# A two-block transformer on one core: the start and the end of its expert loop, and its normalisation chains, put in another order

## The chip, the cores and the metric

The kernel runs on one core of a Trainium2 chip. The metric is the device time of one execution in microseconds (us), and lower is better. Engines are named as in the profile: PE does the matrix products, DVE and ACT the elementwise work, SP issues the DMAs.

## The reference, cut to what matters

Two blocks, one after the other, on 256 tokens of 1024 features in float32. The first is a convolution mixer, cross attention to a memory of 256 rows, and a mixture of experts. The second has two layers: hybrid attention and a gated feed-forward, then retention and a gated feed-forward.

```
logits = hf @ router_w + router_b
top_logits, top_idx = top_k(logits, 4)            # 4 of 32 experts for each token
gates = softmax(top_logits)
...
def step(acc, blk):                               # for each block of rows of one expert
    tok, g, e = blk
    act = clamped_swiglu(h_pad[tok] @ w_gu[e] + b_gu[e])      # 1024 -> 2048 -> 1024
    return acc.at[tok].add((act @ w_down[e] + b_down[e]) * g)
x = layer_norm(ALPHA * x + ff, ln3_g, ln3_b)
for layer in range(2):                            # the second block
    h = modulate(rms_norm(x, g1), shift_m, scale_m);  x = x + gate_m * mixer(h)
    h = modulate(rms_norm(x, g2), shift_f, scale_f);  x = x + gate_f * swiglu(h)
return rms_norm(x, final_norm)
```

The weights of each expert are 8 MB of gate/up and 4 MB of down projection, and every expert is read.

## The kernel before, in words

All engines run one long program each, with semaphores between them. The queue of DMAs is SP's alone: it issues loads in the order in which its program is written, and a load that must wait for its buffer holds up all behind it.

**Weights.** Six ring buffers of 2 MB. Outside the expert loop, buffers 0 to 3 hold weight tiles in turn (`plan.tiles`, buffer `n % 4`). The dense products are done in three passes on split numbers: ACT copies a half tile (a "unit") into `w_high` (L1329), DVE subtracts it from the tile into `ring_low` (L1861), and PE takes `w_high`, `ring_low` and the split activations `x_high`, `x_low`. There are three `w_high` buffers, so the copy of unit u waits for the products of unit u - 3. `w_high` 0 and 1 lie in ring buffer 4, and `x_high`, `x_low` in ring buffer 5.

**The expert loop.** Experts take buffers 0 to 3 for their four gate/up tiles (`gu_ring`) and 4 and 5 for the two down tiles (`down_ring`). SP's loop, iteration e, loads the gate/up tiles of expert e + 2 and the down tiles of expert e + 1, each as soon as PE has taken the tile that lies in the buffer (`m_tile`, shown as expert_taken). PE's loop does the gate/up of expert e + 1 (L977) with the gathering of the next expert's rows (L958) between its tiles, the down projection of e (L1004), the turning of e + 1's result (L987), and the scatter of e (L1014). The first two and the last two experts are peeled off.

**Before the loop.** The cross attention's output product (tiles of `w_xo`) ends in a residual, a normalisation and a turn of the result (`turn_2`, L778). Products for the modulation of the second block (`ada_product`, L809, `ada_reduce`, L817) are slipped in between. Then come the router's logits (L940), the top four on DVE, the ranks (L947 to L951, released by DVE's mask), the gather of the first expert's rows (L958) and its gate/up.

**The residual chains.** After the last expert the sum is normalised with `ln3`; later, before each attention or feed-forward, the sum is scaled by its root mean square (h0 after the experts, h1 after attention, h2 after the first feed-forward, h3 after retention). Such a chain runs for each token half i: residual on DVE (`add_gated`), squares with a sum on ACT (`sum_squares`, L1375, L1377), root on ACT (`rms_root`, L1386), inverse and a diagonal matrix on DVE (`scale_diag`, L1961), turn by that matrix on PE (L776), four evacuations on ACT and four on DVE (`turn_out`, L1398, L1968), split on ACT and DVE (`split_high`, L1339, `split_low`). Then the next block's first product starts (L732, as soon as three of four split pieces are there). `gate_rows(n)` (L785) spreads a row of gates with two PE products, and ACT copies it out (`gate_row_in`, L1416).

Of the kernel before, what the change touches and what calls it, by code (L numbers as in the profile page):

```python
# [26 lines left out]
P = 128  # L27
D = 1024
# [136 lines left out]
def build_program(nc, a, consts1, consts2, decay, params, rows, out):  # L165
    with ExitStack() as ctx:
# [220 lines left out]

        def at(t):
            return ring[t.slot]
# [54 lines left out]
        actT = cut(e0 + 3584, 512).rearrange("p (c j) -> p c j", c=DC)  # L444
        y_s, GT = cut(e0 + 4096, 512), cut(e0 + 4608, 256)
# [5 lines left out]
        bdown = cv_pad[:, :, :].rearrange("p c t -> p (c t)")[:, RH * T:RH * T + D]  # L451
        r1 = r0 + 1792
# [97 lines left out]
        s_attn = split("attn", attn, x_high[:, :, :], x_low[:, :, :])  # L550
# [53 lines left out]
        def _(sp):  # L604
# [15 lines left out]

            load_tile(plan.tiles[0])
# [6 lines left out]
            for t in plan.tiles[4:N1]:  # L628
                if t.n == xv[1].units[0].tile.n:
                    sp.wait_ge(sem("mixed"), 12)  # L630
                    sp.dma_start(rows_1, rows[:, 0:2 * D]).then_inc(sem("rows_in"), 16)
                if t.n == xo[1].units[0].tile.n:
# [5 lines left out]
            def gu_tile(e, k):  # L638
                src = a["w_gu"][0][e, 2 * P * k:2 * P * (k + 1), :]
                sp.dma_start(gu_ring[k], src.rearrange("(p k) n -> p k n", p=P)).then_inc(mloaded[k], 16)  # L640

            def down_tile(e, k):
                src = a["w_down"][0][e, 4 * P * k:4 * P * (k + 1), :]
                sp.dma_start(down_ring[k], src.rearrange("(p k) n -> p k n", p=P)).then_inc(mloaded[4 + k], 16)


            final = {n % RING: n for n in range(N1)}
            for k in sorted(final, key=final.get) + list(range(RING, ERING)):
                if final.get(k) == xo[0].units[0].tile.n:
# [4 lines left out]
                if k < RING:  # L654

                    for name, value in plan.tiles[final[k]].freed:
                        sp.wait_ge(sem(name), value)
                else:
                    sp.wait_ge(sem("mm_done"), PRODUCTS1)
                if k < RING:  # L660
                    gu_tile(0, k)
                else:
                    down_tile(0, k - RING)
            sp.wait_ge(sem("h_tok"), 2)
            sp.dma_start(rows_3, rows[:, 4 * D:6 * D]).then_inc(sem("rows_in"), 16)
            sp.dma_start(c2[:, 0:NC2], consts2).then_inc(sem("c2_in"), 16)
            sp.dma_start(dec, decay.rearrange("p (h t) -> p h t", h=RH)).then_inc(sem("c2_in"), 16)
            sp.wait_ge(sem("rounds_ready"), 1)
            n = sp.value_load(nrounds[0:1, 0:1], min_val=1, max_val=T // CAP)
            for k in range(RING):  # L670
                sp.wait_ge(m_tile[k], 1)
                gu_tile(1, k)
            rest = sp.value_load(nrounds[0:1, 1:2], min_val=NEXP - 2, max_val=T // CAP * NEXP - 2)
            with sp.Fori(0, rest) as e:
                for k in range(RING):
                    sp.wait_ge(m_tile[k], e + 2)
                    gu_tile((e + 2) % NEXP, k)
# [3 lines left out]
            for k in range(2):  # L681
                sp.wait_ge(m_tile[RING + k], rest + 1)
                down_tile(NEXP - 1, k)
            for t in plan.tiles[N1:]:
                if t.n < N1 + RING:

                    sp.wait_ge(m_tile[t.slot], n * NEXP)
# [13 lines left out]
        def _(pe):  # L701
# [232 lines left out]
            ada_reduce(10)  # L934
            ada_product(11)
            wait_evac_all(pe, [turn_2])
            pe.wait_ge(sem("router_in"), 32)
            for i in range(TT):
# [3 lines left out]
            mm.then_inc(sem("r_logits"), 1)  # L942
            ada_reduce(11)
# [9 lines left out]
            def gather(it):  # L953

                pe.wait_ge(sem("m_sel"), it + 1)
                for i in range(TT):
                    for o in range(2):
# [11 lines left out]
            def expert_gate_up(it, tiles):  # L969
# [1705 lines left out]
```

## Time and profile before

| | us |
|---|---|
| three runs | 2258.53, 2261.11, 2263.92 (median 2261.11) |
| the profiled execution | 2261.26 |
| its span on the core | 2259.5 |
| PE busy | 2097.5 |
| DVE busy | 1028.2 |
| ACT busy | 689.1 |
| DMA, bytes read | 650.40 MB, 288 GB/s over the span |

The span is the time from the first to the last instruction of the profiled execution; 1.8 us lie around it. A busy share is a mean over stages with quite different limits, so a change in one stage is read from that stage.

### The profile page before, as it was taken

To read this page: it belongs to the slowest core of one execution; us is meant where nothing else is said; L and a number is where in the kernel's file an instruction comes from. 1 tells how busy PE (TensorE), PEld (TensorE's weight loads), DVE (VectorE), ACT (ScalarE), POOL (GpSimd) and SP (SyncE) were. 2 spreads that over 40 slices of the span, in tenths; PEclk is the share of its full clock that TensorE was granted. 3 is DMA by queue.
4 is the path that set the end of the run, shared out by engine and by line. 5 is a ranking of instruction groups with operands and counts; after the bars stand their busy time and mean duration, and the time that the engine had idled before them with its cause. 6 is when DMAs were issued, how large, how long until landed. Compare 5 with 4: busy or idle time off the path is not lost.

```text
span 2259.5 us, 30417 instructions
## 1 busy us (share of the span) xinstructions
PE 2097.5 (93%) x12502; PEld 1410.3 (62%) x12502; DVE 1028.2 (46%) x1605; ACT 689.1 (30%) x887; POOL 0.6 (0%) x6
## 2 busy tenths in 40 slices
PE   7999998999999999999999998699799989998998
PEld 7999986853333333333333333486599879888996
DVE  5998856342222222222222222564355546465554
ACT  4434554411111111111111111363443344544333
POOL 0000000000000000000000000000000000000000
PEclk9999998989999999999999999799899999999999
DMA  9555567589999999999999999467735545353552
GB/s 316 178 193 185 199 222 279 208 334 412 429 428 429 429 428 429 429 428 429 428 428 429 428 428 398 182 221 260 250 124 187 177 159 187 130 187 121 179 186 84
DMA packets 181929, 652.77 MB, mean 289 GB/s; under 512 B 6704, under 2 KB 70192, under 8 KB 156880
## 3 DMA queue, kind: packets, MB, share of 16 engines
q1 hardware_dynamic: 181840, 651.47, 73.6%
q8 instruction: 70, 1.15, 0.2%
q14 instruction: 19, 0.16, 0.0%
HBM read 650.40 MB, written 1.05 MB: 288 GB/s over the span
## 4 chain that ended last, share of the span: by engine, by line
PE 63%; DMA 31%; DVE 3%; ACT 2%; issue 1%; SPq 0%; DVEq 0%; ACTq 0%
PE bank L741 30%; DMA ring<-w_down 29%; PE bank L762 13%; PE pair L1004 6%; PE bank L977 4%; PE bank L776 1%; PE bank L809 1%; PE pair L809 1%; PE bank L732 1%; PE pair L958 1%; ACT w_high L1329 1%; DVE ring_low L1861 0%; DMA ring<-w_xv 0%; DMA ring<-att_w_o 0%; PE bank L817 0%
## 5 line engine op out<-in xcount | busy, mean ns | idle before, releaser
L1861 DVE TENSOR_TENSOR ring_low<-ring,w_high 128x2048 fp32r<-128x2048 f32 x180 | 407.4, 2267 | 279.4 <-ACT w_high L1329 277.9
L741 PE MATMUL bank<-x_high,w_high 128*128 128x256 f32 x1760 | 502.4, 285 | 17.0 <-DVE ring_low L1861 16.8
L741 PE MATMUL bank<-x_high,ring_low 128*128 128x256 f32 x1760 | 499.0, 284 | 0.0
L741 PE MATMUL bank<-x_low,w_high 128*128 128x256 f32 x1760 | 499.0, 284 | 0.0
L977 PE MATMUL bank<-ring,arena 128*64 128x512 f32 x2048 | 459.1, 597 | 17.7 <-DMA ring<-w_gu 17.1
L1329 ACT ACTIVATE w_high<-ring 128x2048 fp32r<-128x2048 f32 x180 | 340.0, 1892 | 287.4 <-PE bank L762 119.5
L741 PEld LDWEIGHTS bank<-x_high,w_high 128*128 128x128 f32 x1760 | 338.7, 192 | 21.6 <-issue 21.0
L977 PEld LDWEIGHTS bank<-ring,arena 128*64 128x64 f32 x2048 | 142.4, 137 | 324.3 <-issue 268.4
L2271 DVE TENSOR_TENSOR arena<-bank,par 128x512 f32<-128x512 f32 x64 | 44.0, 687 | 649.5 <-PE bank L987 649.5
L741 PEld LDWEIGHTS bank<-x_low,w_high 128*128 128x128 f32 x1760 | 338.7, 192 | 1.0 <-issue 1.0
L741 PEld LDWEIGHTS bank<-x_high,ring_low 128*128 128x128 f32 x1760 | 338.6, 192 | 0.0
L1004 PE MATMUL pair<-ring,arena 128*64 128x512 f32 x1024 | 235.0, 603 | 43.8 <-DMA ring<-w_down 43.8
L762 PE MATMUL bank<-w_high,arena_r 128*128 128x512 f32 x608 | 189.6, 391 | 0.0
L1004 PEld LDWEIGHTS pair<-ring,arena 128*64 128x64 f32 x1024 | 70.7, 138 | 187.3 <-issue 187.3
L762 PEld LDWEIGHTS bank<-w_high,arena_r 128*128 128x128 f32 x608 | 114.2, 188 | 26.8 <-issue 2.4
L762 PE MATMUL bank<-ring_low,arena_r 128*128 128x512 f32 x304 | 118.4, 390 | 0.0
L1599 ACT ACTIVATE arena<-bank 128x512 f32<-128x512 f32 x64 | 34.7, 595 | 230.0 <-PE bank L977 230.0
L1910 DVE SCALAR_TENSOR_TENSOR arena<-a_pad,par,arena 128x256 f32<-128x256 f32 x240 | 98.4, 481 | 0.3
L1614 ACT ACTIVATE arena<-pair 128x512 f32<-128x512 f32 x32 | 19.1, 597 | 240.8 <-PE pair L1004 240.8
L1588 ACT ACTIVATE arena<-pair 128x512 f32<-128x512 f32 x32 | 19.1, 597 | 240.6 <-PE pair L958 240.6
L2289 DVE TENSOR_TENSOR arena<-arena,pair 128x512 f32<-128x512 f32 x124 | 76.7, 680 | 0.0
L762 PE MATMUL bank<-w_high,x_high 128*128 128x512 f32 x160 | 64.6, 404 | 0.4 <-DVE x_low L1868 0.4
(306 smaller groups left out, 1885.6 us busy)
## 6 DMA issues: line engine op xcount, KB each, us to landing
ring<-w_gu SPq DMA_DIRECT2D x128, 2048.0 KB, 24.9
ring<-w_down SPq DMA_DIRECT2D x64, 2048.0 KB, 25.4
ring<-ada_w SPq DMA_DIRECT2D x24, 2048.0 KB, 9.2
ring<-ffn_w_gate_up SPq DMA_DIRECT2D x44, 1024.0 KB, 7.6
ring<-ret_w_in SPq DMA_DIRECT2D x12, 2048.0 KB, 7.9
ring<-w_in SPq DMA_DIRECT2D x10, 2048.0 KB, 7.8
ring<-w_in SPq DMA_DIRECT2D x16, 1024.0 KB, 10.2
ring<-ffn_w_down SPq DMA_DIRECT2D x8, 2048.0 KB, 7.7
```

What stands on the lines that cost most here:

```text
L732: pe.matmul(acc_bank[:, 0:T], w[:, k, 0:P], xs[:, k, :], start=k + n == 0 and arrival == "x_high", stop=k == b.kc - 1 and arrival == "x_sp ...
L741: mm = pe.matmul(acc_bank[:, ch * T:(ch + 1) * T], w[:, k, ch * P:(ch + 1) * P], xs[:, kk, :], start=kk + ch + n == 0, stop=kk == b.kc - 1 ...
L762: mm = pe.matmul(acc_bank[:, :], xs[:, kk, i * P:(i + 1) * P], w[:, k, :], start=kk + n == 0, stop=kk == b.kc - 1 and n == 2)
L809: mm = pe.matmul(ada_bank(i)[o:o + 32, :], silu_c[:, k:k + 32], at(ada[i])[:, k, :], start=k < 4, stop=k >= 4)
L977: mm = pe.matmul(bank[b][64 * o:64 * o + 64, :], xgT[:, k // 4, k % 4, :], gu_ring[t][:, j, D * o + 512 * b:D * o + 512 * b + 512], start= ...
L1004: mm = pe.matmul(bank[7][64 * o:64 * o + 64, :], actT[:, k, :], down_ring[t][:, j, 512 * o:512 * o + 512], start=k == 0, stop=k == DC - 1)
L1329: nc.scalar.activation(high_part(u), raw_part(u), ACT.Copy).then_inc(sem("w_high"), 1)
L1599: nc.scalar.activation(gu_s[b], bank[b][:, :], ACT.Copy).then_inc(sem("m_gus"), 1)
L1861: V.tensor_tensor(low_part(u), raw_part(u), high_part(u).bitcast(F32), ALU.subtract).then_inc(sem("w_low"), 1)
L1910: V.scalar_tensor_tensor(out=conv[:, c, :], in0=a_pad[:, c, tap:tap + T], scalar=pc("conv_a_w", tap * DC + c), in1=conv[:, c, :], op0=ALU. ...
L2271: V.tensor_tensor(tv, bank[2 + b][:, :].rearrange("p (c j) -> p c j", c=8), bias, ALU.add).then_inc(sem("m_vec"), 1)
L2289: V.tensor_tensor(acc[:, i, f], acc[:, i, f], bank[4 + q][:, :], ALU.add).then_inc(sem("m_acc"), 1)
```

## The change

It has five parts.

1. Loads before the loop. The constants of the second block (`consts2`, `decay`) are loaded after the tiles of `w_xq` and no longer behind the router. The first expert's second down tile is loaded behind the second tile of `w_xo`; for that the split of the attention output goes to the arena, which frees ring buffer 5. The rows of `ln3` are no longer loaded as 1 MB spread over 128 partitions: two rows of 4 KB are loaded, and PE spreads them with four products against ones (`spread_row`), which ACT copies out (`row_in`).
2. First expert. Its gate/up tiles go to the buffers in the order in which these come free (`first_slots`, which is 1, 2, 3, 0), and the second expert's loads are issued in the same order of buffers, each with the tile that belongs to its buffer.
3. Router. The logits come directly behind `turn_2`, ahead of `ada_reduce(10)` and `ada_product(11)`; the gather takes the first token half before the second half of `h_tok` is there; DVE writes the second half's addition behind the selection.
4. Last expert. Its down tiles go to gate/up buffers (`last_slots`: 0 and 3), the second in two DMAs; its gates are turned early; its activations have a buffer of their own, its result a bank of its own (`down_last`). The down projection of the expert before it is done in two parts, around the turning of the last one's halves.
5. Chains. In h0 the first token half is accumulated, measured and normalised before the second; its squares come right behind. In h1 to h3 the squares of the first feature half are taken earlier (`first_squares`), and both halves' roots and diagonals come before the evacuations. ACT's copies ahead of `gate_row_in(2)` go as far as the last unit of `ro[0]`, not to the second of `ro[1]`.

The diff, cut to its core:

```diff
+        last_slots = [plan.tiles[N1 + RING - 1 - k].slot for k in range(2)]
...
+        last_of = {plan.tiles[n].slot: n for n in range(N1)}
+        first_slots = sorted(last_of, key=last_of.get)
...
-        s_attn = split("attn", attn, x_high[:, :, :], x_low[:, :, :])
+        s_attn = split("attn", attn, split_big(2), split_big(3))
...
+                if t.n == xo[1].units[0].tile.n:
+                    sp.wait_ge(sem("mm_done"), xq[1].units[1].done)
+                    down_tile(0, 1)
...
-            for k in range(RING):
+            for k in first_slots:
                 sp.wait_ge(m_tile[k], 1)
-                gu_tile(1, k)
+                gu_tile(1, k, k)
...
-            for k in range(2):
-                sp.wait_ge(m_tile[RING + k], rest + 1)
-                down_tile(NEXP - 1, k)
+            for k, slot in enumerate(last_slots):
+                sp.wait_ge(m_tile[slot], rest + 2)
+                part = 4 - 2 * k
+                sp.dma_start(last_ring[k][:, 0:part, :], down_rows(NEXP - 1, k)[:, 0:part, :]).then_inc(mloaded[slot], 16)
+            sp.dma_start(last_ring[1][:, 2:4, :], down_rows(NEXP - 1, 1)[:, 2:4, :]).then_inc(sem("last_rows"), 16)
...
             take_expert(rest + 1, False)
-            finish_expert(rest)
+            turn_gates(rest)
+            down_proj(rest, (0,))
             turn_halves(rest + 1)
+            down_proj(rest, (1,))
             scatter(rest)
+            turn_gates(rest + 1, bank[0])
+            down_last(rest + 1)
             pe.wait_ge(sem("m_acc"), rest * 4 + 8)
-            finish_expert(rest + 1)
             scatter(rest + 1)
...
+            def first_squares(blocks):
+
+                high_until(ahead(blocks[0].groups[1]))
+                ready_roots()
+                for i in range(TT):
+                    sum_squares(i, 0)
...
-            high_until(units_of(ro[1])[1])
+            high_until(units_of(ro[0])[-1])
             gate_row_in(2)
+            first_squares(ro)
             high_until(units_of(gate_up[1][0])[1])
...
                 def then(i):
+                    scale_diag(t, i)
                     if i:
                         turn_out(t, 0)
-                    scale_diag(t, i)
-                    if i:
                         split_low(name, (0,))
```

SP's queue around the first expert, before the change. `ring0` to `ring5` are the weight buffers; expert_taken0 counts the tiles that PE has taken from buffer 0.

```order
L640 DMA ring1<-w_gu 128x4096 [waits mm_done]
L640 DMA ring2<-w_gu 128x4096 [waits mm_done]
L640 DMA ring3<-w_gu 128x4096 [waits ada_product]
L640 DMA ring0<-w_gu 128x4096 [waits ada_product]
...
L665 DMA arena<-rows 128x2048 [waits h_tok]
L666 DMA a_pad<-consts2 128x1408
L667 DMA cv_pad<-decay 128x1024
...
L640 DMA ring0<-w_gu 128x4096 [waits expert_taken0]
L640 DMA ring1<-w_gu 128x4096 [waits expert_taken1]
L640 DMA ring2<-w_gu 128x4096 [waits expert_taken2]
L640 DMA ring3<-w_gu 128x4096 [waits expert_taken3]
```

The same place of the same queue after the change:

```order
L631 DMA ring1<-w_gu 128x4096 [waits mm_done]
L631 DMA ring2<-w_gu 128x4096 [waits mm_done]
L637 DMA ring4<-w_down 128x4096 [waits mm_done]
L631 DMA ring3<-w_gu 128x4096 [waits ada_product]
L631 DMA ring0<-w_gu 128x4096 [waits ada_product]
L631 DMA ring1<-w_gu 128x4096 [waits expert_taken1,rounds_ready]
L631 DMA ring2<-w_gu 128x4096 [waits expert_taken2]
L631 DMA ring3<-w_gu 128x4096 [waits expert_taken3]
L631 DMA ring0<-w_gu 128x4096 [waits expert_taken0]
```

The rows and constants have left this place. Before, each tile of the first expert lay in the buffer of its own number; now its tile 0 lies in buffer 1 and its tile 3 in buffer 0. The second expert's tile 0, which belongs in buffer 0, is now the last of its four loads and waits for the first expert's tile 3.

ACT around the gate row of retention's output, before the change. The two evacuations L1416 take the row that PE spreads between the two output blocks `ro[0]` and `ro[1]`; the copies L1329 ahead of them are those of units of `ro[0]` and, the last two, of `ro[1]`.

```order
L1329 ACTIVATE w_high_53<-ring 128x2048
L1329 ACTIVATE w_high_54<-ring 128x2048
L1329 ACTIVATE w_high<-ring 128x2048
L1416 ACTIVATE arena<-pair 128x512 x2
L1329 ACTIVATE w_high_53<-ring 128x2048
L1329 ACTIVATE w_high_54<-ring 128x2048
```

And after the change (L1382 is the copy, L1477 the row, L1430 the squares):

```order
L1382 ACTIVATE w_high<-ring 128x2048
L1382 ACTIVATE w_high_53<-ring 128x2048
L1477 ACTIVATE arena<-pair 128x512 x2
L1382 ACTIVATE w_high_54<-ring 128x2048
L1382 ACTIVATE w_high<-ring 128x2048
L1444 ACT_TABLE_LOAD
L1444 ACTIVATE small<-eps 128x1
L1430 ACTIVATE arena,small<-arena 128x512
```

The two copies for the first two units of `ro[1]` have moved from ahead of the row to behind it, and the squares have come in behind them.

## Rows read from the trace of the kernel before

**Rows 1.** Stretches: length, busy time and count by engine, granted PE clock, DMA share, GB/s.
```profile
456.00:464.00 8.00, 8.00 (x39) 6.72 (x39) 1.28 (x3) 0.00 (x0) 0.00 (x0) 1.00 0.71 262
480.00:496.00 16.00, 12.18 (x40) 5.72 (x42) 8.36 (x40) 2.10 (x5) 0.00 (x0) 0.57 1.00 423
1400.00:1408.00 8.00, 6.17 (x28) 2.04 (x30) 0.00 (x0) 0.71 (x2) 0.00 (x0) 1.00 0.64 227
700.00:1000.00 300.00, 276.57 (x1288) 99.02 (x1290) 74.04 (x183) 39.38 (x81) 0.00 (x0) 1.00 1.01 429
```

**Rows 2.** PE in order of time, router to second expert: start, length, line, idle before.
```profile
472.10 1.05 PE L817 MATMUL pair<-rows,c 128*128 128x1 f32 x8
...
474.94 3.76 PE L940 MATMUL pair<-arena 128*128 128x32 f32 x32
...
481.84 0.64 PE L947 MATMUL pair<-arena,c 128*128 128x32 f32 x2 [2.28 <-DVE arena L2208]
...
491.89 8.44 PE L977 MATMUL bank<-ring,arena 128*64 128x512 f32 x32
500.26 1.98 PE L1034 MATMUL bank<-cv_pad,arena 32*128 32x512 f32 x4
...
503.94 7.04 PE L977 MATMUL bank<-ring,arena 128*64 128x512 f32 x32
...
515.51 7.09 PE L977 MATMUL bank<-ring,arena 128*64 128x512 f32 x32 [0.62 <-issue]
```

**Rows 3.** SP's DMA issues in order of time, second and third expert.
```profile
496.94 34.75 SPq L640 DMA_DIRECT2D ring<-w_gu  x8
```

**Rows 4.** PE and ACT in order of time, the last two experts.
```profile
1405.49 3.65 PE L1004 MATMUL pair<-ring,arena 128*64 128x512 f32 x16 [1.20 <-DMA ring<-w_down]
...
1417.87 0.66 PE L993 MATMUL pair<-c,arena 128*128 128x128 f32 x2 [5.65 <-DVE arena L2258]
1418.46 9.36 PE L1004 MATMUL pair<-ring,arena 128*64 128x512 f32 x32
1427.87 0.60 ACT L1614 ACTIVATE arena<-pair 128x512 f32<-128x512 f32 x1 [1.52 <-PE pair L1004]
1428.52 1.99 PE L1014 MATMUL pair<-arena 64*128 64x512 f32 x8 [0.70 <-ACT arena L1614]
```

**Rows 5.** DVE and PE in order of time, the chain h0.
```profile
1429.68 0.69 DVE L2311 TENSOR_TENSOR arena<-arena,pair 128x512 f32<-128x512 f32 x1 [1.01 <-PE pair L1014]
...
1441.64 3.75 PE L776 MATMUL bank<-c,arena 128*128 128x128 f32 x16 [11.14 <-issue]
...
1453.89 0.36 PE L732 MATMUL bank<-x_high,w_high 128*128 128x256 f32 x1 [0.70 <-ACT x_high L1339]
```

**Rows 6.** PE and ACT in order of time, chain h2, and PE in chain h3.
```profile
1837.40 2.05 PE L776 MATMUL bank<-c,arena 128*128 128x128 f32 x16 [3.12 <-DVE c L1961]
1840.20 1.33 ACT L1339 ACTIVATE x_high<-arena 128x512 fp32r<-128x512 f32 x2
1841.43 0.61 ACT L1377 ACTIVATE arena<-arena 128x512 f32<-128x512 f32 x1
1845.15 1.50 ACT L1398 ACTIVATE arena<-bank,mod,gscale 128x128 f32<-128x128 f32 x4 [2.69 <-PE bank L776]
1847.52 0.36 PE L732 MATMUL bank<-x_high,w_high 128*128 128x256 f32 x1 [0.88 <-ACT x_high L1339]
...
2050.04 2.05 PE L776 MATMUL bank<-c,arena 128*128 128x128 f32 x16 [1.77 <-DVE c L1961]
...
2060.16 0.55 PE L732 MATMUL bank<-x_high,w_high 128*128 128x256 f32 x1 [0.70 <-ACT x_high L1339]
```

**Rows 7.** PE, ACT and DVE in order of time, between retention's two output blocks.
```profile
2024.59 1.88 PE L785 MATMUL pair<-arena,ones 128*128 128x512 f32 x4
2027.00 1.91 ACT L1329 ACTIVATE w_high<-ring 128x2048 fp32r<-128x2048 f32 x1
2029.01 2.28 DVE L1861 TENSOR_TENSOR ring_low<-ring,w_high 128x2048 fp32r<-128x2048 f32 x1
```

More of the change, by code:

```diff
@@ L635, in _ @@
                 load_tile(t)
[L638 to L649, printed above, removed]
+                if t.n == xo[1].units[0].tile.n:
+                    sp.wait_ge(sem("mm_done"), xq[1].units[1].done)
+                    down_tile(0, 1)
+            for k, slot in enumerate(first_slots):
+                if last_of[slot] == xo[0].units[0].tile.n:
                     sp.wait_ge(sem("x_split"), s_attn[2])
@@ L933, in _, with logits @@
             turn(t_2)
[L934 to L938, printed above, removed]
+            def logits(i):
+                for g in turn_2.groups[2 * i:2 * i + 2]:
+                    wait_evac(pe, g)
                 for k in range(DC):
@@ L941, in _, with spread_row @@
                                    start=k == 0, stop=k == DC - 1)
-            mm.then_inc(sem("r_logits"), 1)
-            ada_reduce(11)
+                return mm
+            def spread_row(q):
+                if q >= 2:
+                    pe.wait_ge(sem("row3_in"), q - 1)
+                part = slice(64 * (q // 2), 64 * (q // 2) + 1)
+                pe.matmul(bank[2 + q % 2][:, :], ones[part, :], row_3[part, 512 * (q % 2):512 * (q % 2 + 1)], start=True,
+                          stop=True).then_inc(sem("row3_mm"), 1)
+            pe.wait_ge(sem("router_in"), 64)
+            logits(0)
+            logits(1).then_inc(sem("r_logits"), 1)
+            ada_reduce(10)
+            ada_product(11)
             pe.wait_ge(sem("r_mask"), 1)
@@ L952, in _, with gather @@
                       stop=True).then_inc(sem("r_pos"), 1)
-            def gather(it):
+            ada_reduce(11)
+            spread_row(0)
+            def gather(it, first=False):
                 pe.wait_ge(sem("m_sel"), it + 1)
                 for i in range(TT):
+                    if first:
+                        pe.wait_ge(sem("h_tok"), i + 1)
                     for o in range(2):
@@ L1006, in down_proj, with down_last @@
                     mm.then_inc(m_tile[RING + t], 1)
+            def down_last(e):
+                for t, s in enumerate(last_slots):
+                    pe.wait_ge(sem("m_act"), e * 2 + (1 + t))
+                    for j in range(4):
+                        if j == 0:
+                            pe.wait_ge(mloaded[s], (e + 2) * 16)
+                        elif t and j == 2:
+                            pe.wait_ge(sem("last_rows"), 16)
+                        k = 4 * t + j
+                        for o in range(2):
+                            mm = pe.matmul(bank[1][64 * o:64 * o + 64, :], last_actT[:, k, :],
+                                           last_ring[t][:, j, 512 * o:512 * o + 512], start=k == 0, stop=k == DC - 1)
+                    mm.then_inc(m_tile[s], 1)
             def scatter(e):
@@ L1768, in _ @@
             gate_row_in(0)
+            first_squares(ao)
             high_until(units_of(gate_up[0][0])[1])
             feed_forward(0)
+            first_squares(down[0])
             high_until(units_of(rq[0])[1])
-            ready_roots()
-            for i in range(TT):
-                sum_squares(i, 0)
             turn_rms(t_h[2], "h2")
```

174 lines of the change are left out of this document (102 added, 72 removed).

## The prediction, made before the changed kernel ran

> **What bounds the kernel now.** I read the stretches first, then PE's and SP's rows around both ends of the loop, then the residual chains. In the middle of the expert loop the DMA engines have no free time, at 429 GB/s, while PE is busy 277 of 300 us [rows 1]. There the time is bytes over rate, and only two things move the loop's end: when its steady stream of loads begins, and what follows the last landing. Before the loop PE and DVE wait for each other, and the DMA has room: in 456 to 464 one gate/up tile of 2.1 MB is all it moves [rows 1]. Behind the loop, PE is idle 5.65 us for the last expert's gates and then takes 9.36 us for a down projection of two tiles, one of which took 3.65 just before [rows 4]; the half of the clock is missing there. Then come four residual chains in which PE waits: 11.14 us ahead of h0's first turn [rows 5], 3.12 ahead of h2's, 1.77 ahead of h3's [rows 6].
>
> **Start of the loop: 1.3 us gained.** The logits move from 474.94 to where `ada_reduce(10)` stands, 472.10: 2.84 earlier [rows 2]. DVE needs 3.14 from their end to the mask (478.70 to 481.84), so the mask comes at 479.0, and the two moved ada items fill that wait until 478.7. The ranks also wait for ACT's copy of that product, 0.6 by the copy in [rows 4], so they start at 479.4, 2.4 earlier. From ranks to the first gate/up took 10.05, with PE half of the time at its lower level (0.57 over 480 to 496 [rows 1]). Now PE has hardly a gap from the logits on, so I take the higher level; the gather starts with one token half, and two of the four spread products, 0.99 each by the pair of like shape at 500.26 [rows 2], lie in waits. I make it 7.2: gate/up at 486.6. With the lower level it is 10.05 and one product, 490.5. The first expert then takes 19.1 as before (491.89 to 510.98): 1.4 less for its first two tiles at the higher level (8.44 against 7.04), one spread product and the small gate turn more. It ends at 505.7 instead of 510.98.
>
> PE could start the second expert 4.5 later (as from 510.98 to 515.51), at 510.2. But its tile 0 goes to buffer 0, which holds the first expert's last tile and is now loaded last. Buffer 3 comes free a tile earlier, at 502.1. A tile alone takes up to 7 (the 456 to 464 stretch [rows 1]), one behind it 2.1 MB / 429 GB/s = 4.9. So tile 0 lands at 502.1 + 7 + 4.9 = 514.0, and PE starts at 514.2 instead of 515.51. The third expert's loads follow PE's taking of that tile (the eight issues from 496.94 to 531.7 [rows 3] hold the second and third expert's), and from there the stream is full in both kernels. So 5 us of gain on PE become 1.3 on the stream, and a new PE wait of 4 us appears. The 2.2 MB of rows and constants that leave this place win nothing by themselves: they passed while the stream waited for the same releases. Moved behind `w_xq` they and the early down tile lie in stretches like 456 to 464. Bounds: -3 (lower level, or PE's wait drops it) to +1.5.
>
> **End of the loop: 8.2 gained.** Now the halves of the last expert are turned in the 1.20 wait ahead of 1405.49 [rows 4], and the gates need no accumulation first. From 1409.14, the end of the last but one down projection: ACT's copy and handing over 0.7, scatter 1.99, gates 0.4, two down tiles of 3.65, again 0.7. The last scatter starts at 1420.3 instead of 1428.52. The loads cover it: in 1400 to 1408 the DMA was idle a third of the time (0.64 [rows 1]), since the last down tiles waited for buffers 4 and 5. The gate/up buffers are free earlier, so the two tiles follow 1405.4 directly and end at 1415.2; PE needs the last rows at 1417.7. If that cover of 2.5 went, each us more would cost one; at worst the tiles come as late as before and 5 of the 8.2 stay.
>
> **Chain h0: 3.6 gained.** From the first accumulation, 1429.68, to the first product, 1453.89, took 24.2 [rows 5]. In the new order, counted from the accumulation: one token half accumulated, measured and normalised, 5.85 (four steps of 0.69, then two of twice the length, and small ones); the other half accumulated and measured 8.75; first diagonal 9.25; second half normalised 12.05; its squares and root on ACT 13.7; four evacuations of 1.50 and two splits of 1.33 [rows 6] 16.5; the copy of the second unit, 1.91 by [rows 7], 18.4; evacuations 19.9, third split piece 20.55. So 20.6, with DVE and PE beside it.
>
> **Chains h1 to h3: 12.1 gained.** In h2, 13.2 us pass from the end of the previous products (1837.40 less 3.12) to the next first product at 1847.52; ACT does the first half's evacuations and 1.33 of splits before it squares the second half at 1841.43 [rows 6]. Now the first feature half's squares are done long before, and the second half's residual (1.6 behind the last product), squares, root, inverse and diagonal (1.6) no longer queue behind the first half's evacuations. Counted from the last product in h3: root 2.65, evacuations 4.15, splits 5.45, evacuations 7.0, third split 7.7, product 7.8, where [rows 6] give 2060.16 less 2048.27, 11.9: 4.1 gained. h2, whose last units are shorter, comes out at 8.45 instead of 13.2: 4.8. h1, of h3's pattern, I put at 3.2. Bounds for the three: 5 (only PE's idle before the first turns goes) to 14.
>
> **Retention's gate row: 4.8 lost.** ACT works in its program's order. Its copies for the first units of `ro[1]` now stand behind the gate row, which PE spreads only after `ro[0]`, until 2026.47. ACT then takes the row and starts the copy at 2027.00; 1.91 later DVE starts its 2.28 [rows 7]. So `ro[1]` starts at 2031.3 instead of 2026.5, where these halves were ready. Bounds: 0 (if they are not missed) to 7 (with the clock below).
>
> **Clock: 1.5 lost.** PE gets two waits of 4 and 4.8 us, and h0's first product comes sooner after idling. The row at 1418.46 shows the price: 2.06 more for two tiles behind an idle 5.65 [rows 4]. I take 1.5 for the three places, between 0 and 6. The Trainium skill ("TensorE: Matmul & The Clock Gate", section "Why this matters for your kernels") asks for no long idle gaps between bursts of matmuls, since the clock then drops; it speaks against both new waits. By that rule both drop for sure, and at the row's price of 2.06 twice the sum would be 2.6 us worse; the rows of this loop, with PE idle 1.20 before tiles of 3.65, do not show where the border is.
>
> **Sum.** 1.3 + 8.2 + 3.6 + 12.1 - 4.8 - 1.5 = 18.9. The profiled execution took 2261.26 (span 2259.5), which is 0.15 above the median of the three runs, 2261.11. So 2242.
>
> **Rivals.** (a) The loop starts late: PE keeps the lower level through the router, as it did before (0.57), the first expert ends 4 later, and with it the second's tile 0. The stream starts 2.7 late instead of 1.3 early, and the second wait adds 1 to 2: 2247 to 2248. For it: the rows at 480 to 496; against: PE's gap of 2.28 is filled. (b) The gate row costs nothing and no clock is lost: 18.9 + 6.3 = 25 gained, 2236. Against it stands the order of ACT's rows. (c) The chains give 5 instead of 12, because another link (DVE's diagonal for the first half now stands ahead of the second half's residual) is as late as the squares were: 2249. (d) The last expert's down tiles land late, and the tail and the chains give only what the gate row and the clock take: 2258 to 2263, no change. (e) Slower: PE holds the lower level all through the first expert and the wait behind it, from the ranks to 514. Each us of its 26 us of work there costs another, the second expert's tile 0 follows the last tile, and the stream is late by as much: up to 26 lost, 2266. It decides from 20 us on, that is, from a stretch of about 40 us at half clock; the mean of 0.57 in 480 to 496 was over before 503.94, where two tiles take 7.04 again.
>
> **How the numbers follow.** The forecast, 2238 to 2246, gets 0.52; (a) 0.17, (b) 0.13, (c) 0.10, (d) 0.04, (e) 0.04. From 2236 to 2250 lie the forecast, nearly all of (a) and (c) and about half of (b): 0.8. A measurement of this kernel can tell about 0.2%, 4.5 us, from no change. Faster than that are the forecast and (a) to (c), 0.92; within it (d), 0.04; slower (e), 0.04.
>
> **What would show it.** Logits directly behind `turn_2`, and the second expert's first product waiting for a gate/up load some 4 us, close to 514. At the loop's end, the product of 1405.49 [rows 4] starting 1 to 2 us earlier, and about 16 us, not 24.2, from it to the first accumulation of the last expert. Some 20.6 us from that to h0's first product. PE idle about 5 us behind the row of [rows 7], waiting for `ring_low`. From last to first product 8 to 8.5 us in h1 to h3. I would be wrong if the stream's start moves by more than 4 us either way, if PE's clock is low in long stretches of the first expert, or if the chains still wait for squares.

## The result: 0.4% faster where 0.85% was forecast

| | kernel before | after |
|---|---|---|
| median, us | 2261.83 (11 runs, 2257.59 to 2266.14) | 2255.28 (11 runs, 2245.68 to 2256.9) |
| ratio | | 0.9964, 95% interval 0.9953 to 0.9975 |
| profiled execution, its span | 2261.26, 2259.5 | 2256.12, 2254.3 |

By the medians the kernel is 6.6 us faster; the ratio is taken over the means, which differ by 8.1. 2242 was forecast, with a range of 2236 to 2250. The direction is right, well over half of the gain of 18.9 is missing. The start of the expert loop, forecast as a gain of 1.3, is a loss of 13.6.

**Start of the loop.** Stretches of the profile after, with the columns of [rows 1]:

```profile
480.00:496.00 16.00, 15.18 (x53) 5.98 (x54) 8.85 (x44) 4.26 (x8) 0.00 (x0) 0.61 0.83 353
494.00:502.00 8.00, 8.00 (x23) 2.65 (x22) 0.47 (x3) 1.68 (x3) 0.00 (x0) 0.62 0.01 2
524.00:532.00 8.00, 4.63 (x14) 1.43 (x16) 2.66 (x9) 0.42 (x1) 0.00 (x0) 0.57 0.28 119
1400.00:1408.00 8.00, 5.45 (x26) 1.40 (x22) 0.14 (x1) 0.00 (x0) 0.00 (x0) 1.00 1.00 424
```

In 480 to 496 PE is now busy 15.18 of 16 us, where [rows 1] have 12.18, and still the granted clock is 0.61: the gaps are filled, the clock is as low as before. In steps of four us from 478 on it is 0.70, 0.87, 0.55, 0.50 and 0.50. In 494 to 502 no load moves at all, since the second expert's loads wait for PE to take the first expert's first tile. In 524 to 532 PE waits, and the clock is low again.

PE in order of time, which answers to [rows 2] (L820 `ada_product`, L951 logits, L971 ranks, L960 spread products, L987 gather, L1007 gate/up):

```profile
475.50 3.73 PE L951 MATMUL pair<-arena 128*128 128x32 f32 x32 [0.28 <-DVE arena L2038]
...
480.34 3.23 PE L820 MATMUL pair<-ring,silu_c 128*32 128x512 f32 x16
484.39 0.38 PE L971 MATMUL pair<-arena,c 128*128 128x32 f32 x2 [0.82 <-ACT c L1515]
...
486.46 2.07 PE L960 MATMUL bank<-arena,ones 1*128 1x512 f32 x2
488.46 3.68 PE L987 MATMUL pair<-arena 128*64 128x512 f32 x8
492.07 2.07 PE L960 MATMUL bank<-arena,ones 1*128 1x512 f32 x2
...
497.13 5.10 PE L1007 MATMUL bank<-ring,arena 128*64 128x512 f32 x16
...
511.03 7.04 PE L1007 MATMUL bank<-ring,arena 128*64 128x512 f32 x32
...
527.37 8.78 PE L1007 MATMUL bank<-ring,arena 128*64 128x512 f32 x32 [5.39 <-DMA ring<-w_gu]
```

The spread products take 2.07, not 0.99, and stand ahead of the gather, the turn and the first tile. The ranks wait for ACT's copy of `ada_product(11)`, which took 3.23 where 1.93 was usual. Then PE waits 5.39 for the second expert's tile 0 and does its first two tiles in 8.78, where [rows 2] have 7.09. From here on everything is 13.56 late, as SP's issue of the next down tiles shows, before:

```profile
535.88 3.72 SPq L644 DMA_DIRECT2D ring<-w_down  x2
```

and after:

```profile
549.44 3.72 SPq L637 DMA_DIRECT2D ring<-w_down  x2
```

**End of the loop and h0**, which answer to [rows 4, 5] (L1007 the last gate/up tile, L1049 the last expert's down projection, L1059 scatter, L2388 the first accumulation, L743 h0's first product):

```profile
1408.45 3.65 PE L1007 MATMUL bank<-ring,arena 128*64 128x512 f32 x16 [1.10 <-DMA ring<-w_gu]
...
1418.31 3.65 PE L1034 MATMUL pair<-ring,arena 128*64 128x512 f32 x16
...
1424.94 7.09 PE L1049 MATMUL bank<-ring,arena 128*64 128x512 f32 x32
1432.77 1.99 PE L1059 MATMUL pair<-arena 64*128 64x512 f32 x8 [0.74 <-issue]
1433.90 0.69 DVE L2388 TENSOR_TENSOR arena<-arena,pair 128x512 f32<-128x512 f32 x1 [7.61 <-PE pair L1059]
...
1453.86 0.36 PE L743 MATMUL bank<-x_high,w_high 128*128 128x256 f32 x1 [1.42 <-ACT x_high L1392]
```

The last gate/up tile of the kernel before:

```profile
1395.64 3.65 PE L977 MATMUL bank<-ring,arena 128*64 128x512 f32 x16 [1.23 <-DMA ring<-w_gu]
```

The last down projection takes 7.09 without a wait ahead of it, where [rows 4] have a wait of 5.65 and 9.36. From the start of the last gate/up tile to the first accumulation, 34.04 has become 25.45; from there to h0's first product, 24.2 has become 19.96. So h0's first product starts at 1453.86, where [rows 5] have 1453.89: the start's loss has eaten both gains.

**Chains h2 and h3 and the gate row**, which answer to [rows 6, 7] (L787 the turns, L743 the next block's first product, L796 the gate row, L1382 the copy, L1931 DVE's subtraction):

```profile
1831.00 2.05 PE L787 MATMUL bank<-c,arena 128*128 128x128 f32 x16 [1.07 <-DVE c L2031]
...
1838.25 0.55 PE L743 MATMUL bank<-x_high,w_high 128*128 128x256 f32 x1 [2.27 <-ACT x_high L1392]
...
2016.43 1.88 PE L796 MATMUL pair<-arena,ones 128*128 128x512 f32 x4
2018.84 3.70 ACT L1382 ACTIVATE w_high<-ring 128x2048 fp32r<-128x2048 f32 x2
2020.77 4.49 DVE L1931 TENSOR_TENSOR ring_low<-ring,w_high 128x2048 fp32r<-128x2048 f32 x2 [16.17 <-ACT w_high L1382]
2023.17 0.76 PE L773 MATMUL bank<-w_high,arena_r 128*128 128x512 f32 x1 [4.86 <-issue]
...
2048.45 2.05 PE L787 MATMUL bank<-c,arena 128*128 128x128 f32 x16 [0.40 <-DVE c L2031]
...
2055.69 0.36 PE L743 MATMUL bank<-x_high,w_high 128*128 128x256 f32 x1 [2.27 <-ACT x_high L1392]
```

h2 takes 8.32 from the end of the previous products (1831.00 less 1.07) to 1838.25, h3 7.64, where [rows 6] give 13.24 and 11.89. Behind the gate row PE is idle 4.86 us: ACT's copy at 2018.84 and DVE's subtraction at 2020.77 stand in line behind the row. The first product afterwards takes 0.76 where 0.40 is usual at full clock.

### The profile page after: what moved, and what is told of

It is laid out like the page before. It is cut to its first block, busy times and chain, and to the rows that moved or that the text cites. A ratio compares the mean times of both kernels' runs of the same rounds, so it can differ in the third digit from the quotient of the medians.

```text
span 2254.3 us, 30440 instructions
## 1 busy us (share of the span) xinstructions
PE 2105.5 (93%) x12510; PEld 1411.0 (63%) x12510; DVE 1027.8 (46%) x1605; ACT 690.1 (31%) x891; POOL 0.6 (0%) x6
## 4 chain that ended last, share of the span: by engine, by line
PE 64%; DMA 30%; DVE 2%; ACT 2%; issue 1%; SPq 0%; DVEq 0%; ACTq 0%
PE bank L752 30%; DMA ring<-w_down 28%; PE bank L773 13%; PE pair L1034 6%; PE bank L1007 4%; PE bank L820 1%; PE pair L820 1%; PE pair L987 1%; PE bank L743 1%; PE pair L1059 1%; ACT arena L1451 1%; DMA ring<-w_xv 1%; DVE ring_low L1931 1%; PE bank L828 0%; DMA ring<-att_w_o 0%
## 5 line engine op out<-in xcount | busy, mean ns | idle before, releaser
L1931 DVE TENSOR_TENSOR ring_low<-ring,w_high 128x2048 fp32r<-128x2048 f32 x180 | 407.2, 2267 | 289.1 <-ACT w_high L1382 287.6
L1007 PE MATMUL bank<-ring,arena 128*64 128x512 f32 x2048 | 460.9, 598 | 23.1 <-DMA ring<-w_gu 23.1
L1382 ACT ACTIVATE w_high<-ring 128x2048 fp32r<-128x2048 f32 x180 | 339.6, 1891 | 257.8 <-PE bank L752 117.6
L1007 PEld LDWEIGHTS bank<-ring,arena 128*64 128x64 f32 x2048 | 142.4, 138 | 331.8 <-issue 271.6
L1034 PE MATMUL pair<-ring,arena 128*64 128x512 f32 x992 | 225.4, 598 | 41.8 <-DMA ring<-w_down 41.7
L773 PE MATMUL bank<-w_high,arena_r 128*128 128x512 f32 x672 | 211.4, 394 | 5.3 <-issue 4.9
L773 PEld LDWEIGHTS bank<-w_high,arena_r 128*128 128x128 f32 x672 | 127.6, 190 | 36.8 <-issue 8.2
L773 PE MATMUL bank<-ring_low,arena_r 128*128 128x512 f32 x336 | 132.0, 393 | 0.0
L1649 ACT ACTIVATE arena<-pair 128x512 f32<-128x512 f32 x32 | 19.1, 597 | 241.6 <-PE pair L987 241.6
L773 PEld LDWEIGHTS bank<-ring_low,arena_r 128*128 128x128 f32 x336 | 63.8, 190 | 13.1
```

What stands on the lines that cost most here:

```text
L773: mm = pe.matmul(acc_bank[:, :], xs[:, kk, i * P:(i + 1) * P], w[:, k, :], start=kk + n == 0, stop=kk == b.kc - 1 and n == 2)
L1007: mm = pe.matmul(bank[b][64 * o:64 * o + 64, :], xgT[:, k // 4, k % 4, :], gu_ring[t][:, j, D * o + 512 * b:D * o + 512 * b + 512], start= ...
L1034: mm = pe.matmul(bank[7][64 * o:64 * o + 64, :], actT[:, k, :], down_ring[t][:, j, 512 * o:512 * o + 512], start=k == 0, stop=k == DC - 1)
L1382: nc.scalar.activation(high_part(u), raw_part(u), ACT.Copy).then_inc(sem("w_high"), 1)
L1931: V.tensor_tensor(low_part(u), raw_part(u), high_part(u).bitcast(F32), ALU.subtract).then_inc(sem("w_low"), 1)
```

## The experiments

The theory after the comparison: the loss lies at the start alone, made of the spread products on PE's path at the lower clock and of the buffers' order; the rest came as forecast, and the gate row cost its bubble and the clock behind it. The rival: the low clock of the router decides, and neither rows nor buffers matter. Each run's edit is made on the changed kernel unless it says otherwise; each time is a median. The kernel before, measured beside them, took 2262.69, 2261.56 and 2262.34 in three groups of runs, so a microsecond between two runs' medians says nothing.

**Buffers of the first expert.**

```diff
-                gu_tile(0, k, slot)
+                gu_tile(0, slot, slot)
...
-            for k in first_slots:
+            for k in range(RING):
                 sp.wait_ge(m_tile[k], 1)
...
-            expert_gate_up(0, (0,), first_slots)
+            expert_gate_up(0, (0,))
```

> The changed kernel with one thing undone: the first expert's gate/up tiles go to the buffers of their own numbers again (loads still in the order in which buffers come free), and the second expert's loads are issued 0, 1, 2, 3. Theory: all four tiles of the first expert have landed before PE starts with it, so the order of buffers wins nothing there, and it is what makes PE wait 5.39 us for the second expert's tile 0 and work on at the lower clock (8.78 for two tiles where 7.09 is usual). Undone, PE starts the second expert without a wait and the stream of loads is 5.4 + 1.7 = 7.1 us earlier: 2248 where the changed kernel has 2255.3. Rival: the stream is late because of the router's low clock alone, and the second expert would wait for another of its tiles: 2253 to 2255.

Measured: 2248.66 (0.9937, 0.9923 to 0.995), 6.6 less than the changed kernel. PE, last turn of the first expert and the second expert:

```profile
523.32 1.23 PE L1017 MATMUL bank<-c,arena 128*128 128x128 f32 x8
525.20 7.09 PE L1007 MATMUL bank<-ring,arena 128*64 128x512 f32 x32 [0.65 <-issue]
```

The wait of 5.39 is down to the 0.65 that stands in this place in the kernel before as well (0.62), and the two tiles take 7.09. By these lines the order of buffers cost 4.7 and the clock behind the wait 1.7. PE comes to this place 2.56 later than in the changed kernel's profile, as the clock came back at 503 and not at 500. The run on the gate row (below) has the changed kernel's start and also the clock back at 503: there SP issues the next down tiles at 552.42, here at 545.57, 6.85 earlier.

**Rows by DMA.**

```diff
-            spread_row(0)
...
-            row_in(0)
...
+            sp.wait_ge(sem("h_tok"), 2)
+            sp.dma_start(rows_3, rows[:, 4 * D:6 * D]).then_inc(sem("row3_in"), 16)
             sp.wait_ge(sem("rounds_ready"), 1)
```

> The changed kernel with the rows of ln3 loaded by one DMA of 1 MB again (behind h_tok, where the DMA is idle for 8 us in the changed kernel) and without the four spread products and ACT's four copies. Theory: the spread products stand on PE's path, since they run at half clock (2.07 a pair, not 0.99): 1.85 ahead of the gather, 1.25 ahead of the turn of inputs, 1.25 ahead of the first tile, 1.05 behind it, 5.4 together, which the start of the stream follows: 2250. Rival: they lie in waits for DVE and ACT, and PE would wait instead, perhaps at the lower clock for longer: 2254 to 2256.

Measured: 2248.23 (0.993, 0.9916 to 0.9943), 7.1 less. PE, gather, first tile and second expert:

```profile
486.45 3.52 PE L985 MATMUL pair<-arena 128*64 128x512 f32 x8
490.76 0.72 PE L993 MATMUL pair<-c,arena 128*128 128x128 f32 x4 [0.79 <-ACT arena L1643]
492.23 3.65 PE L1005 MATMUL bank<-ring,arena 128*64 128x512 f32 x16 [0.75 <-ACT arena L1647]
...
519.94 8.99 PE L1005 MATMUL bank<-ring,arena 128*64 128x512 f32 x32 [5.36 <-DMA ring<-w_gu]
```

The first tile starts at 492.23 instead of 497.13 and runs at full clock, 3.65 instead of 5.10. That is more than the 5.4 expected: in this profile the clock is back by 490 without the spread products, and not at 500. The wait for tile 0 is as long as before, 5.36, only earlier.

**Gate row.**

```diff
-            high_until(units_of(ro[0])[-1])
+            high_until(units_of(ro[1])[1])
             gate_row_in(2)
```

> The changed kernel with ACT's copies ahead of the gate row of retention's output as far as the second unit of ro[1] again; nothing else. Theory: PE's idle 4.86 us behind the gate row goes, and the half clock behind it, 2.7 over the following products (24.88 from first to last product of ro[1], 22.2 before): 7.5 gained, 2248. Rival: the bubble is a wait that is only moved (the squares of the residual or the next weights are late then): 0 to 2 gained. The start of the loop is as in the changed kernel, and its profile is a second look at the 3.2 us by which that one was late ahead of the router.

Measured: 2247.23 (0.9922, 0.9907 to 0.9937), 8.05 less. PE around the gate row:

```profile
2018.52 1.88 PE L796 MATMUL pair<-arena,ones 128*128 128x512 f32 x4
2019.83 0.80 PE L773 MATMUL bank<-w_high,arena_r 128*128 128x512 f32 x1
```

The next product follows without an idle gap. From h2's first product to the end of `ro[1]` it is 201.88 us, where the changed kernel has 209.80 and the kernel before 200.75.

**End and chains alone.** The kernel before with parts 4 and 5 and its own line for the gate row; all of parts 1 to 3 left out.

```diff
+            turn_gates(rest)
+            down_proj(rest, (0,))
             turn_halves(rest + 1)
+            down_proj(rest, (1,))
...
+            first_squares(ro)
             high_until(units_of(gate_up[1][0])[1])
```

> The kernel before with parts 4 and 5 alone (end of the loop and chains), and with ACT's copies ahead of retention's gate row as before; parts 1 to 3 (loads before the loop, buffers of the first experts, router) are left out. Theory: the whole shortfall lies at the start of the loop and the gate row, so the sum of the other terms comes in full: 8.6 at the loop's end, 4.2 in h0, 13.5 in h1 to h3 and behind them: 2235.5 where the kernel before has 2261.8. Rival: part of the ends' gain is there only since the loop starts late (loads for the last expert's down tiles waiting less): 2243 or more.

Measured: 2235.52 (0.9878, 0.9863 to 0.9893), as the theory had it. PE, second expert, last scatter and h0's first product:

```profile
517.74 7.09 PE L988 MATMUL bank<-ring,arena 128*64 128x512 f32 x32 [0.61 <-issue]
...
1421.15 1.99 PE L1040 MATMUL pair<-arena 64*128 64x512 f32 x8 [0.74 <-issue]
...
1442.24 0.55 PE L742 MATMUL bank<-x_high,w_high 128*128 128x256 f32 x1 [2.70 <-ACT x_high L1368]
```

From the last gate/up tile (1396.82) to the first accumulation (1422.28) it is 25.46 and from there 19.96, as in the changed kernel: these gains don't hang on the late start. This is the lowest median of the study; the intervals of two kernels below, with three and four corrections, overlap with its own.

**Start alone.** Parts 1 to 3 on the kernel before. The diff shows one place against the changed kernel, of which parts 4 and 5 are taken back.

```diff
-            for k, slot in enumerate(last_slots):
-                sp.wait_ge(m_tile[slot], rest + 2)
...
+            for k in range(2):
+                sp.wait_ge(m_tile[RING + k], rest + 1)
+                down_tile(NEXP - 1, k)
```

> Parts 1 to 3 alone (loads before the loop, buffers of the first experts, router) on the kernel before; end of the loop, chains and gate row as before. Theory: the start alone is a loss. The stream of loads is 13.56 us later in the changed kernel's profile than in that of before; about 3 of it came ahead of the router and is in the profile of the kernel with the old start too. So 10.6 slower than before: 2273. Rival: most of the 13.56 is this execution's clock, and the start is worth what was forecast or nothing: 2259 to 2264.

Measured: 2275.2 (1.0062, 1.0048 to 1.0076): 13.6 us slower than the kernel before. PE, logits, first tile and second expert:

```profile
473.68 5.38 PE L949 MATMUL pair<-arena 128*128 128x32 f32 x32 [0.28 <-DVE arena L2027]
...
499.66 5.18 PE L1005 MATMUL bank<-ring,arena 128*64 128x512 f32 x16
...
531.09 9.95 PE L1005 MATMUL bank<-ring,arena 128*64 128x512 f32 x32 [6.50 <-DMA ring<-w_gu]
```

Here the clock fell within the logits. With the run before, the sum closes: 13.6 lost at the start, 27.2 gained behind it, 8.05 lost at the gate row make 5.5 gained; 6.6 was measured.

**Router order.**

```diff
+            ada_reduce(10)
+            ada_product(11)
             pe.wait_ge(sem("router_in"), 64)
             logits(0)
             logits(1).then_inc(sem("r_logits"), 1)
-            ada_reduce(10)
-            ada_product(11)
```

> The changed kernel with only the order of the router undone: ada_reduce(10) and ada_product(11) ahead of the logits again, ada_reduce(11) directly behind them. Theory: the ranks wait for the copy of ada_product(11), which ran at half clock behind the logits (3.23 where 1.92 is usual), so the earlier logits win nothing: the logits come 2.9 later, the ranks 0.3 to 0.8 later: 2255 to 2256. Rival: it is the new order that lowers the clock so early, and the old one gives 3 to 5 us back: 2251.

Measured: 2254.58 (0.9967, 0.9956 to 0.9978), no difference from the changed kernel. PE's ranks:

```profile
483.73 0.64 PE L972 MATMUL pair<-arena,c 128*128 128x32 f32 x2 [1.49 <-DVE arena L2278]
```

The ranks start 13.08 behind the start of the result's turn (470.65 to 483.73), where the changed kernel has 11.83 (472.56 to 484.39) and the kernel before 12.48. So of the 2.64 by which the logits come earlier at most 1.25 reach the ranks; the rest is spent waiting for `ada_product(11)` at half clock, and no gain in time can be seen.

**The kernel before, a second profile.**

> The kernel before, unchanged, for a second profile. All five profiles with any edit show half clock in 434 to 438 (granted clock 0.60 to 0.66) and reach the router 2.8 to 3.2 us later than the one profile of before (1.00 there). Theory: that is the execution, not the change, and this profile shows it too, with the turn of the result at 472 instead of 469.4. Rival: it comes with the edits (the start and size of the program): 469.4 again.

Measured: 2257.51 in one run. The turn of the result starts at 470.82, between the two numbers, and 434 to 438 has full clock. Over all 13 profiles eight have the lower clock in part of that stretch, the changed kernel and the one with parts 4 and 5 alone among them, and five do not, among them the kernel with the start alone. The kernel with the old router order on top of three corrections and the one with added products (both below) differ only behind the logits, and they have 0.57 and 1.00 there. In the eight the turn starts at 472.05 to 472.80, in four of the five at 470.65 to 470.82. The fifth, the first profile of the kernel before, is another 1.4 earlier: its granted clock over 380 to 400 was 0.86, where the other twelve have 0.79 to 0.83. So the 3.2 us by which the changed kernel's profile was late at the router belong to the execution.

**Three corrections together** (buffers, rows, gate row).

> The changed kernel with the three corrections of the runs on buffers, rows and gate row together. Theory: the three add where they don't share time. The second expert then starts when PE is through with the first, about 515.2 by the run on the rows (turn of the halves ends 514.5, 0.65 more), where the kernel with only the ends and chains starts it at 517.74 and takes 2235.5: 2233. Rival: without the wait for tile 0 the second expert waits for another tile or the third's loads come as late, and the start is no better than that of before: 2235.5 or more.

Measured: 2236.87 (0.9887, 0.9872 to 0.9902): nearer to the rival's number, though the interval, 2233 to 2239, just holds the theory's. The profile is of an execution of 2239.51, the slowest of four. PE's first tile:

```profile
494.96 6.43 PE L1005 MATMUL bank<-ring,arena 128*64 128x512 f32 x16 [2.91 <-DMA ring<-w_gu]
```

With PE early, the first expert's tile 0, which is in buffer 0 again, is the last to land, and the second expert starts at 520.73, not at 515.2. Here the new order of buffers serves: the run with rows by DMA keeps it, and its first tile waits for no load. But it only hands the wait to the second expert (5.36 there).

**The old router order on top of these three** (the diff of the router run).

> The kernel with the three corrections (buffers, rows, gate row) and the old order of the router too. Theory: in the kernel with three corrections PE waited 2.91 for the first expert's tile 0, whose buffer 0 is released by ada_product(11); that product stood behind the logits (483.6) and comes at 476 in the old order. So the tile lands by 491 to 492, PE needs it at 492.2, the wait and the slow products behind it (6.43 for a tile that takes 3.65) go, and the second expert starts at 515 to 517, not 520.73: 2232 to 2233 where that kernel takes 2236.9. Rival: bytes decide, the tile lands at 495 in any order of the router: 2236 to 2237.

Measured: 2237.89 (0.9889, 0.9873 to 0.9904); the expected 2232 did not come. PE's first tile and the second expert:

```profile
494.19 6.24 PE L1005 MATMUL bank<-ring,arena 128*64 128x512 f32 x16 [0.75 <-ACT arena L1647]
...
519.76 7.09 PE L1005 MATMUL bank<-ring,arena 128*64 128x512 f32 x32 [0.62 <-issue]
```

The wait for the load is gone, as the theory had it, but the clock is low until 499 and the tile takes 6.24. What is left of parts 1 to 3 here (constants earlier, early down tile, gather by halves) shows no gain over the kernel without them (2235.5); the intervals overlap.

**Spread products over all rows.**

```diff
-                pe.matmul(bank[2 + q % 2][:, :], ones[part, :], row_3[part, 512 * (q % 2):512 * (q % 2 + 1)], start=True,
+                pe.matmul(bank[2 + q % 2][:, :], ones[:, :], row_3[:, 512 * (q % 2):512 * (q % 2 + 1)], start=True,
```

> The changed kernel, its four spread products reading all 128 partitions of ones and of the row buffer in place of one partition (same shape of result, same time on PE; the other partitions hold no rows, so ln3's gain and offset are not the reference's). Theory: a product of one row does so little in the array that the clock does not come back while three of them stand among the first expert's products (it came back at about 500 in the changed kernel and at 490 without them); with 128 rows it is back some 5 us earlier: 2251. Rival: rows don't matter, only the time and the waits: 2254 to 2256.

Measured: 2253.81 (0.9957, 0.9943 to 0.9971); the time can't be told from the changed kernel's. PE, third spread product, first tile, second expert:

```profile
495.14 1.02 PE L960 MATMUL bank<-arena,ones 128*128 128x512 f32 x2
496.09 3.65 PE L1007 MATMUL bank<-ring,arena 128*64 128x512 f32 x16
...
525.36 9.73 PE L1007 MATMUL bank<-ring,arena 128*64 128x512 f32 x32 [5.86 <-DMA ring<-w_gu]
```

The third product runs at full clock, 1.02 instead of 2.07, and so does the first tile. The second expert starts 2.0 earlier, but its wait is longer and its two tiles take 9.73: 0.95 is given back. The clock is back at 493 here, and between about 500 and 503 in the five profiles with products of one row. That the rows read matter for the clock is seen in the products of this one profile, not in the time.

**Waits filled with wide products**, on the kernel with all four corrections.

```diff
+            fill(9)
             pe.wait_ge(sem("r_mask"), 1)
...
+            fill(5)
             gather(0, True)
```

> The kernel of the run before this one (all four corrections) with 14 added products of 128x512 whose result nobody reads: 9 behind ada_reduce(11), in PE's wait for the mask, and 5 ahead of the first gather. Theory: the clock falls in the router because PE has little to do there (products of 32 and 1 columns, and waits); with the waits filled by wide products the granted clock stays at 1.0 over 480 to 492, the gather takes 1.9 instead of 3.6 and the small products half, 3 to 4 us earlier: 2229. Rival: it falls by then anyway, the added products take 0.43 each at half clock, 6 us, and delay ranks and gather: 2233 to 2237.

Measured: 2242.4 (0.9911, 0.9896 to 0.9926), 4.5 slower. PE, the added products, gather, second expert:

```profile
482.22 9.92 PE L972 MATMUL bank<-arena,ones 128*128 128x512 f32 x18
...
497.48 1.94 PE L992 MATMUL pair<-arena 128*64 128x512 f32 x8
...
524.63 7.09 PE L1012 MATMUL bank<-ring,arena 128*64 128x512 f32 x32 [0.61 <-issue]
```

The clock does come back during them (0.98 over 486 to 490, 0.50 without them) and the gather takes 1.94. But each product is two instructions, which I had not counted, and the ranks start 21.2 behind the start of the result's turn, where the kernel without them has 12.5. The price is larger than the gain; a smaller number was not tried.

## Why the prediction was wrong, step by step

The step that failed is **the start of the loop**, "1.3 us gained". The rows of both profiles, from the logits to the second expert's two tiles:

| part | forecast, us | measured, us |
|---|---|---|
| start of the logits | 2.84 earlier | 0.56 later (3.2 late ahead of them, 2.64 gained) |
| logits to ranks (6.90 before) | 7.3 | 8.89 |
| ranks to first gate/up (10.05) | 7.2 | 12.74 |
| first expert's gate/up (19.09) | 19.1 | 20.94 |
| from there to the second expert (4.53) | 8.5 | 9.30 |
| its first two tiles (7.09) | 7.09 | 8.78 |
| sum | 1.3 earlier | 13.6 later |

- **The clock.** "Now PE has hardly a gap from the logits on, so I take the higher level" was false. PE had hardly a gap, and the clock was 0.61. It fell at about 480, right behind the logits (products of 32 columns) and in those of one column; the moved `ada_product(11)`, three spread products of one row and the gather then ran at the lower clock for most of their time. Filled gaps did not keep the clock. That the kind of product decides is argued, not shown; the runs with all rows and with wide products speak for it, in one profile each. Rival (a) had named this, but priced it with one spread product on the path (490.5 for the first tile); three stand there, at double the price, and 2247 was too low for that as well.
- **What lay on the path.** Two of the spread products were said to lie in waits. Three stood between ranks and first tile at 2.07 each. The run without them has only 0.79 and 0.75 of waiting in their places and needs 4.7 less from the turn of the result to the first tile (19.88, not 24.57); it gains 7.1 in all.
- **The buffers' order.** The new wait for tile 0 was seen and its length was about right (8.5 against 9.30), but it was booked against a gain on PE that did not come. Undone, it gives 6.6.
- **3.2 us** of the table belong to the execution, but the loss is not smaller by that much: the second profile of before, 1.46 later at the turn of the result, issues the next down tiles at 535.36, 0.5 earlier than the first. With the old start SP issues them at 535.36, 535.88 and 538.12 in three profiles, with the new one at 549.44, 552.42 and 554.34, and the start alone costs 13.6 by the medians. That the table's sum is 13.6 as well is partly luck.

The other terms:

- **End of the loop:** 8.2 forecast, 34.04 less 25.45 is 8.6. The mechanism is the one named for what follows the last but one down projection. The product of 1405.49 was to start 1 to 2 us earlier, and did not: it comes 9.85 behind the last gate/up tile before and 9.86 after. DMA's third of idle time in 1400 to 1408 [rows 1] is gone: the same place of the loop, now 12.8 later (1412.8 to 1420.8), has 1.00.
- **h0:** 3.6 forecast, 4.25 measured.
- **h1 to h3:** 12.1 forecast (3.2, 4.8, 4.1); measured 3.3, 4.9 and 4.25, together 12.5. The squares were the late link, and nothing as late stood behind them, so rival (c) is out.
- **Gate row:** 4.8 forecast; PE's idle 4.86 (5.4 more than before from the row to the next product). The term was right, and with the clock behind it one line has it back: 8.05 measured.
- **Clock behind the waits:** 1.5 for three places was too little: 1.7 behind the second expert's wait and 2.5 behind the gate row (24.88 from the start of `ro[1]` to its end, where the run with the old line has 22.37). The granted clock is 0.57 over 524 to 532 and 0.50 over 2024 to 2028. "TensorE: Matmul & The Clock Gate" of the Trainium skill, section "Why this matters for your kernels", asks for no long idle gaps; the prediction named both waits under it, and by that rule the sum was 2.6 worse. The trace agrees: both dropped the clock, and 4.2 came in place of 1.5. The clock behind the chains' first products was left out of the sum but for h0, and it moved too. Behind h2 it is 0.53 to 0.62 for four us, where the kernel before has 0.92 and 1.00, and the stretch from there to the gate row is 1.1 longer; behind h1 it is 1.00, where the kernel before has 0.50, and the stretch to h2 is 2.0 shorter. The gate-row run, with the same chains, has 0.50 behind both, so this too differs between executions.

What stays open: when the clock falls in the router and when it returns. In the 13 profiles it falls between 475 and 483 and comes back between 489 and 503 (486 with the added products; with three corrections it falls again at 493 and is back by 501). Leaving out the one-row products, and giving them all rows, both brought it back earlier; the kernel with all four corrections has neither and still had it low until 499.

## What to carry to other kernels

A stage that sets when a long stream of loads begins is to be costed at the clock that its own rows show, and a product slipped into it counts as on the path until the row of a wait says otherwise. When a buffer's order is turned round so that one reader has its tile first, look at who comes next in that buffer: the wait goes there. A gain that is certain at the end of a loop can be paid back at its start, so run each end alone; here the end without the start beats both kernels by 0.9 to 1.2%.

## What the runs showed of the hardware that was not expected

PE can be busy nearly without a gap and be granted the lower clock: 15.18 of 16 us busy at 0.61, with products of 32 columns, of one column and of one row, a gather of 3.68 us and an `ada_product` of 3.23. Four products of one row (two instructions each, 1.1 us at full clock) stood in a stretch of low clock that lasted until about 500 to 503 in five profiles; with 128 rows, of the same length, it was over by 494 in the one profile taken, and the third took 1.02 and not 2.07. Executions differ by up to 3.4 us ahead of the router (469.36 to 472.80), most of it from two places: a stretch of four us with a granted clock of 0.57 to 0.72 in eight profiles and 1.00 in five, and 380 to 400, with 0.79 and 0.86 in two profiles of the same kernel.
